# Block attention two heads at a time, with its table of position offsets made one block earlier

### What does this kernel compute?

```python
z = h @ P['od_w_in'][o]
q, k, v, u = _split(z, [dC, dC, dC, dD])
q = rmsnorm(q.reshape(B, L, H_C, HD_C), P['moba_gq'][o])
k = rmsnorm(k.reshape(B, L, H_C, HD_C), P['moba_gk'][o])
...
s = jnp.einsum('hqd,hqnkd->hqnk', qq, ksel).astype(jnp.float32) * scale
s = s + bias_t[hix[..., None], rel_bucket(rel)].astype(jnp.float32)
s = jnp.where(oo[..., None] & (rel >= 0), s, -jnp.inf)
p = jax.nn.softmax(s.reshape(H, qb, -1), axis=-1).reshape(s.shape)
return jnp.einsum('hqnk,hqnkd->hqd', p.astype(vsel.dtype), vsel)
```

### What does the change do?

Scores and values are issued for two heads together, alternating between them: the even head uses rows (or output columns) 0 to 63 of the array, the odd head 64 to 127. All engines now go pair by pair: scores of both, values of the pair before, transposes of both; VectorE does both scores and then both normalisations. The table of offsets is made after the first tile of the first feed-forward block, stored at once, and gathered before `od_in`; the temporaries move to the space of `ovt`, `osb`, `opt` and `ssc`. The matrices of the state-space part (`s5_matrices`) move from step 4 of the heads to step 7.

```diff
@@ make_plan
+    def attend_pairs(name, n, between):
+        for j in range(n // 2):
+            pair = (2 * j, 2 * j + 1)
+            order.extend([("S", name, i) for i in pair])
+            between(2 * j)
+            if j:
+                order.extend([("O", name, i - 2) for i in pair])
+            between(2 * j + 1)
+            order.extend([("PT", name, i) for i in pair])
+        between(n)
+        order.extend([("O", name, i) for i in (n - 2, n - 1)])
...
-            order.extend([("bx",), ("bs", 0), ("bs", 1)])
+            order.extend([("bs", 0), ("bs", 1)])
@@ GpSimd, ffn
+                if l == 0:
+                    drained(pool, ("bx",))
+                    pool.dma_start(A["bias_x"], bxs).then_inc(bx_stored, 16)
...
-            drained(pool, ("bx",))
-            pool.dma_start(A["bias_x"], bxs).then_inc(bx_stored, 16)
@@ ScalarE
+                for j in range(n // 2):
+                    pair = (2 * j, 2 * j + 1)
+                    for i in pair:
                         head_exp(name, i)
+                    after(2 * j)
+                    if j:
+                        for i in pair:
+                            head_out(name, i - 2, hd)
+                    after(2 * j + 1)
+                    for i in pair:
+                        head_turned(name, i)
...
             ffn(0)
             norm(norms.index(("mix", 1)))
+            bx = A["bias_x"]
+            act.wait_ge(bx_stored, 16)
+            act.dma_start(hank, bass.AP(tensor=bx.tensor, offset=bx.offset,
+                                        ap=[[1, 128], [512, H], [1, 384]])).then_inc(bias_in, 16)
...
             headnorm("moba", 8, T, 1.0 / HD, head_rows, meanwhile)
-            act.wait_ge(hn_done, hn_no[("moba", 4)] + 1)
-            act.dma_start(hank, ...
@@ TensorE
+            def scores_of_pair(name, j, q, k):
+                b = [open_(("S", name, 2 * j + p)) for p in range(2)]
+                for qt in range(2):
+                    for p in range(2):
+                        ps = slice(64 * p, 64 * p + 64)
+                        ins = mm(b[p][:, qt * L:(qt + 1) * L], q[ps, j, qt * 128:(qt + 1) * 128], k[ps, j, 0:L])
+                        if qt:
+                            close(ins, ("S", name, 2 * j + p))
+            def values_of_pair(name, j, vt):
+                _, ptb = att_buf[name]
+                b = [open_(("O", name, 2 * j + p)) for p in range(2)]
+                for p in range(2):
+                    drained(pe, ("PT", name, 2 * j + p))
+                for kt in range(2):
+                    for p in range(2):
+                        hh_ = 2 * j + p
+                        ins = mm(b[p][64 * p:64 * p + 64, 0:L], vt[:, kt, hh_ * 64:(hh_ + 1) * 64],
+                                 ptb[:, p, kt * L:(kt + 1) * L], kt == 0, kt == 1)
...
-                if i == 4:
+                if i == 7:
                     s5_matrices()
@@ VectorE
-                for i in range(n + 1):
-                    if i < n:
+                for j in range(n // 2):
+                    pair = (2 * j, 2 * j + 1)
+                    for i in pair:
                         scores(i)
-                    if i >= 1:
-                        normalise(i - 1)
-                    after(i)
+                    for i in pair:
+                        normalise(i)
+                    for i in pair:
+                        after(i)
...
-            wt = lambda i, n: place(TABTMP + i * 1024, NT, n)[0]
+            wt = lambda i, n: place((ovt_at, ovt_at + 1024, ovt_at + 2048, ssc_at)[i], NT, n)[0]
```

More of the change, by code:

```diff
@@ L164, in memory @@
         lin(f"wo{l}", KC, 4, 2048)
-    def attend(name, n, between):
-        for i in range(n + 2):
-            if i < n:
[L169 to L175, removed]
+    def attend_pairs(name, n, between):
[9 more added lines that the diff above has]
+        order.extend([("O", name, i) for i in (n - 2, n - 1)])
     def ffn(l):
-        lin(f"gu{l}", 2 * FT, 2, 2048, after=lambda m: m or order.append(("ss", "ffn", l)))
+        lin(f"gu{l}", 2 * FT, 2, 2048,
+            after=lambda m: m or order.extend([("ss", "ffn", l)] + [("bx",)] * (l == 0)))
         lin(f"down{l}", KC, 1, SLOTW)
@@ L254, in make_plan, with pages @@
     order.extend([("vt", 0), ("vt", 1)])
-    def pages(i, part):
-        if part:
-            return
+    def pages(i):
         if i == 0:
             order.append(("self",))
-        if i == 4:
+        if i == 7:
             order.extend([("s5ab", 0), ("s5ab", 1), ("s5k",)])
@@ L279, in value_pages @@
             order.append(("so", "moba", i // 2))
-    attend("moba", H, pages)
+    attend_pairs("moba", H, pages)
     for i in range(NT // 2):
@@ L583, in build @@
         hank, e = place(e, H, 384)
+        ovt_at = e
         ovt, e = place(e, 2, 512)
@@ L590, in build @@
         spt = [place(e + 512 * k, 4, 4, 32)[0] for k in range(4)]
+        ssc_at = e
         ssc, e = place(e, 2, 1024)
@@ L602, in build @@
         s0 = 16 * T
-        TABTMP = s0
         tmpy = zo[:, 0:4, :]
@@ L916, in samples_out, with attend_pairs @@
                 drain(f(dst[:, i // 2, :], bank(key)[:, :], ACT.Copy), key)
-            def attend(name, n, hd, after=None):
-                for i in range(n + 2):
-                    if i < n:
+            def attend_pairs(name, n, hd, after):
+                for j in range(n // 2):
+                    pair = (2 * j, 2 * j + 1)
+                    for i in pair:
                         head_exp(name, i)
[L922 to L926, removed]
-                        after(i)
+                    after(2 * j)
[5 more added lines that the diff above has]
+                        head_turned(name, i)
+                after(n)
+                for i in (n - 2, n - 1):
+                    head_out(name, i, hd)
             def head_exp_straight(name, i):
@@ L1220, in ffn @@
                 norm(n_)
+                if l == 0:
+                    copy_out(("bx",), bxs, bank(("bx",))[0:8, 0:512])
                 for i in range(FT + 2):
@@ L1257, in meanwhile @@
                 if i == 2:
-                    copy_out(("bx",), bxs, bank(("bx",))[0:8, 0:512])
                     for j in range(2):
@@ L1261, in _ @@
             headnorm("moba", 8, T, 1.0 / HD, head_rows, meanwhile)
-            bx = A["bias_x"]
-            act.wait_ge(bx_stored, 16)
-            act.wait_ge(hn_done, hn_no[("moba", 4)] + 1)
-            act.dma_start(hank, bass.AP(tensor=bx.tensor, offset=bx.offset,
-                                        ap=[[1, 128], [512, H], [1, 384]])).then_inc(bias_in, 16)
             def page_weights(k):
@@ L1319, in inputs_out @@
                     drain(f(xt5[:, i % 2, m, 1, :], b[:, 0:LS], ACT.Copy, scale=-1.0), key)
-            attend("moba", H, 64, beside_heads)
+            attend_pairs("moba", H, 64, beside_heads)
             for i in range(NT // 2):
@@ L1472, in transposes, with attend_pairs @@
                 end(ins)
[L1474 to L1483, removed]
+            def attend_pairs(name, n, q, k, vt, between):
+                for j in range(n // 2):
+                    scores_of_pair(name, j, q, k)
+                    between(2 * j)
+                    if j:
+                        values_of_pair(name, j - 1, vt)
+                    between(2 * j + 1)
+                    head_turn(name, 2 * j)
+                    head_turn(name, 2 * j + 1)
+                between(n)
+                values_of_pair(name, n // 2 - 1, vt)
+            def scores_of_pair(name, j, q, k):
[16 more added lines that the diff above has]
+                                 ptb[:, p, kt * L:(kt + 1) * L], kt == 0, kt == 1)
+                        if kt:
+                            close(ins, ("O", name, hh_))
             def head_scores(name, i, hd, q, k):
@@ L1871, in ffn @@
                         norm(norms.index(("ffn", l)))
+                    if m == 0 and l == 0:
+                        b = begin(("bx",))
+                        pe.wait_ge(relb_ready, 1)
+                        end(mm(b[0:8, :], relb[0:33, :], cst("hotx", 512, p=33)))
                 for m in range(KC):
@@ L1896, in _ @@
                 if m == 2:
-                    b = begin(("bx",))
                     pe.wait_ge(relb_ready, 2)
-                    end(mm(b[0:8, :], relb[0:33, :], cst("hotx", 512, p=33)))
                     for i in range(2):
@@ L2027, in value_pages @@
                             slot_done(ins, "pv", n + j // 2)
-            attend("moba", H, 64, zo[:, 0:4, :], zo[:, 4:8, :], ovt, pages)
+            attend_pairs("moba", H, zo[:, 0:4, :], zo[:, 4:8, :], ovt, pages)
             for i in range(NT // 2):
@@ L2190, in head_steps, with attend_pairs @@
                 return scores, normalise
-            def attend(name, n, hd, scale, after):
+            def attend_pairs(name, n, hd, scale, after):
                 scores, normalise = head_steps(name, hd, scale)
-                for i in range(n + 1):
```

(13 more changed lines are left out.)

### Where does the old version spend its time?

How to read it: one execution, slowest core, us unless ns; L and a number is a source line. 1 busy time by engine, 2 the same in 40 slices (tenths; PEclk the granted TensorE clock), 3 DMA queues, 4 the chain that set the end, 5 groups by cost and what they waited for, 6 DMA issues and landing times.

```text
span 1062.0 us, 21451 instructions
## 1 busy us (share of the span) xinstructions
PE 1005.8 (95%) x8612; PEld 891.3 (84%) x8612; DVE 711.4 (67%) x1519; ACT 429.7 (40%) x812; POOL 103.4 (10%) x204
## 2 busy tenths in 40 slices
PE   7997998999999999999999888898999999999996
PEld 5876986988897999999997564467899799999996
DVE  6865628763865789896647575478275578999552
ACT  3443225534664543445322102432266454444320
POOL 0010002311010012121000000000100001212100
PEclk9988999978999999999999997879999999999999
DMA  8331023521495454555444898855845445455531
GB/s 347 124 120 41 4 86 119 193 88 62 150 393 195 166 182 177 189 198 202 173 144 160 306 323 269 313 159 200 349 171 180 179 165 193 168 196 195 211 119 42
DMA packets 41573, 192.49 MB, mean 181 GB/s; under 512 B 4602, under 2 KB 5754, under 8 KB 24578
## 3 DMA queue, kind: packets, MB, share of 16 engines
q1 hardware_dynamic: 35858, 165.30, 44.4%
q0 software_dynamic: 4576, 24.25, 6.0%
q10 hardware_dynamic: 1040, 1.57, 0.4%
HBM read 183.74 MB, written 7.35 MB: 180 GB/s over the span
## 4 chain that ended last, share of the span: by engine, by line
PE 73%; issue 9%; DVE 9%; ACT 3%; SPq 2%; DMA 2%; POOL 0%; DVEq 0%; ACTq 0%; POOLq 0%
PE bank L1358 72%; DVE work L2080 3%; DMA ring<-in_pool_k 2%; PE bank L1361 2%; SPq L679 1%; DVE work L2083 1%; ACT work L838 1%; DVE ring_r L2080 1%; SPq L652 1%; ACT work_r L838 1%; DMA x<-in_x 1%; DVE work L2955 1%; DVE tmp L2083 0%; DVE sq L2080 0%; DVE mix_r L2080 0%
## 5 line engine op out<-in xcount | busy, mean ns | idle before, releaser
L1358 PE MATMUL bank<-h_r,ring_r 128*128 128x264 f32 (+1 forms) x896 | 237.7, 286 | 0.3 <-DVE ring_r L2080 0.3
L838 ACT ACTIVATE work_r<-ring 128x2048 fp32r<-128x2048 f32 (+1 forms) x60 | 125.1, 2089 | 191.0 <-PE bank L1358 191.0
L1358 PE MATMUL bank<-h_r,work_r 128*128 128x264 f32 x704 | 200.8, 285 | 0.0
L1358 PE MATMUL bank<-sq_r,work_r 128*128 128x264 f32 x704 | 199.9, 284 | 0.0
L2080 DVE TENSOR_TENSOR ring_r<-ring,work_r 128x2048 fp32r<-128x2048 f32 (+1 forms) x60 | 150.2, 2506 | 46.9 <-ACT work_r L838 46.9
L1358 PE MATMUL bank<-h,ring 128*128 128x264 f32 x736 | 175.2, 395 | 3.4 <-DMA ring<-in_od_in 3.4
L1358 PEld LDWEIGHTS bank<-h,ring 128*128 128x128 f32 x736 | 141.8, 194 | 31.0 <-issue 6.1
L1358 PEld LDWEIGHTS bank<-h_r,ring_r 128*128 128x128 f32 x896 | 162.5, 188 | 0.9 <-issue 0.6
L1358 PE MATMUL bank<-work_r,ring_r 128*128 128x264 f32 (+1 forms) x480 | 135.8, 283 | 0.0
L1358 PEld LDWEIGHTS bank<-sq_r,work_r 128*128 128x128 f32 x704 | 132.5, 188 | 0.1
L1358 PE MATMUL bank<-work_r 128*128 128x264 f32 x704 | 129.7, 285 | 3.0 <-DVE ring_r L2080 2.9
(11 more groups left out here) (277 smaller groups left out, 1328.0 us busy)
## 6 DMA issues: line engine op xcount, KB each, us to landing
ring<-in_gu SPq DMA_DIRECT2D x44, 1024.0 KB, 4.9
ring<-in_down SPq DMA_DIRECT2D x16, 1408.0 KB, 6.2
ring<-in_pool_k SPq DMA_DIRECT2D x64, 256.0 KB, 3.7
ring<-in_pool_v SPq DMA_DIRECT2D x64, 256.0 KB, 4.0
ring<-in_ev_in_a SPq DMA_DIRECT2D x8, 1024.0 KB, 6.6
ring<-in_ev_in_b SPq DMA_DIRECT2D x8, 1024.0 KB, 4.8
work<-in_cv POOLq DMA_DIRECT2D x8, 1024.0 KB, 18.1
ring<-in_od_in SPq DMA_DIRECT2D x8, 1024.0 KB, 5.7
```

The lines of the kernel that those rows point to most:

```text
L838: return nc.scalar.activation(out, in_, func, **k)
L1358: return nc.tensor.matmul(out, lhsT, rhs, start=start, stop=stop, skip_group_check=True)
```

### What were the times without the change?

| what | value |
|---|---|
| median of three runs | 1061.75 us (1061.21 to 1063.65) |
| the profiled execution, and its span | 1063.81 us, 1062.0 us |
| TensorE busy | 1005.8 us, 95% of the span |
| VectorE busy | 711.4 us, 67% |
| ScalarE busy | 429.7 us, 40% |
| chain that ended last, TensorE's share | 73% |
| mean granted clock of TensorE | 0.961 |

### What happened to the run time?

Change in run time: -1.1%.

The kernel after takes 1049.97 us (median of 4 runs, 1047.37 to 1054.48) against 1061.67 us for the kernel before on the same chip: a ratio of 0.9886, 95% interval 0.9862 to 0.9911, about 12.1 us less. The profiled execution took 1051.21 us, its span is 1049.4 us.

What follows compares the result with a forecast made beforehand. Transfers were taken to bound about 600 to 655 us, the heads through TensorE 655 to 698. Table 4, matmuls 4, waits 4, less 1 for VectorE's idling gave 11 us saved: 1050.5 us, between 1043 and 1059.

Steps and rivals of the forecast that it cites:

- about 4 us for the table: Before the projection: gathering the 1.57 MB offset table at about 556 us shortens the full-DMA stretch; about 4 us gained.
- about 7 for the pairs: In the heads: two per round on opposite array halves; 4 us from matmuls, 4 from waits, less 1 for VectorE.
- the saving in matmuls: In the heads: a pair costs what one head cost; 8.5 us of TensorE work goes, 4 us counted as gain.
- the waits: From 655 to 698 us: TensorE waits at each head for VectorE's normalised weights, 2.52 us at the worst.
- One reading in it: From about 600 to 655 us: transfers set the pace, with DMA engines full at 382 GB/s from 600 to 620.
- The 3 to 4 us forecast here: In the heads: one more head inside the wait for key pages and one latency chain per pair; 3 to 4 us.
- The strongest way to be slower: In the heads: pairs break the staggering, four waits of some 4 us; early gather delays projection's weights; about 1067 us; slower 0.08.
- the 1 us allowed for it: In each pair: VectorE has nothing to do between its scores and ScalarE's exponentials; about 1 us a pair lost.

### Why was the prediction right, and what of its reasons was not?

The forecast of 1050.5 us met a measured 1049.97. It came from two claims, about 4 us for the table and about 7 for the pairs, and both totals hold: each half run alone, the table took 0.43% off the time before (some 4.6 us) and the pairs 0.75% (some 8 us). Inside the second, the split does not: the saving in matmuls was larger than priced, the waits did not shrink, and two effects of the clock that had no term, some 3 us each, cancelled. That part of the hit is luck.

**The table: right.** The claim was that a gather of 1.57 MB, issued into a stretch in which the DMA engines were full, costs that stretch its own transfer time, 4.1 us, and costs nothing where TensorE never waits. With the gather alone put back, the wait of the projection for its weights rose from 0.77 to 2.49 us and the next wait for key pages from 0.98 to 3.04, and the kernel took 1056.39 us. With the early table alone and heads one by one it took 1058.25 us, 0.43% less than before. Where the gather now runs, TensorE was busy 17.00 us of the 17 from 553 to 570 us, as before. From the start of the projection to the last key pages it was 99.96 to 102.17 us in the six kernels with the early gather, 103.89 and 104.92 in the two with the late one. The Trainium skill, "DMA: Bandwidth & Descriptors", section "Issuing engines are not separate DMA queues", says that transfers started by different engines run on the same 16 DMA engines and interleave. The traces agree: with ScalarE's gather beside them, SyncE's weights for `od_in` took a median of 11.0 us to land, without it 7.8.

One reading in it was too wide. The prediction let the transfers set the pace from 600 to 655 us, but the DMA engines are full only to about 620; from 620 to 640 us they are busy 0.82 before and 0.75 after. There SyncE's queue sets the pace: loading the page numbers and issuing the last 32 key pages takes it 31.89 us before and 31.53 after, in which from 620 to 649 us it waited for TensorE 0.9 us before and not at all after, and in both kernels it stands in the chain that ended last. The early gather helps because this run of issues begins at 613.16 us instead of 618.63.

**The pairs: right in size, not in the split.** The prediction said that behind the key pages the heads set the pace through TensorE: two heads for the time of one, "8.5 us of TensorE work goes, perhaps half of it inside the stretch paced by transfers", so 4 us gained; and 3 to 4 us more from one head more in the wait for key pages and one chain of waits per pair. The stretch from the last key pages to the state-space part, in one profiled execution of each of the eight kernels (us; waits are the stretch less TensorE's busy time; work is busy time times the mean granted clock, an estimate of the time at full clock; the DMA share is the busy share of the DMA engines):

| kernel | stretch | waits | busy | clock | work | DMA share |
|---|---|---|---|---|---|---|
| before | 44.41 | 5.85 | 38.56 | 0.81 | 31.2 | 0.80 |
| early table, heads one by one | 44.50 | 5.84 | 38.66 | 0.81 | 31.3 | 0.79 |
| after | 33.91 | 5.62 | 28.29 | 0.85 | 24.0 | 0.94 |
| pairs, gather late | 33.55 | 6.87 | 26.68 | 0.90 | 24.0 | 0.95 |
| pairs, matmuls head after head | 33.30 | 5.08 | 28.22 | 0.85 | 24.0 | 0.97 |
| pairs, last values first | 35.91 | 7.24 | 28.67 | 0.86 | 24.7 | 0.94 |
| pairs, last key pages first | 32.73 | 6.43 | 26.30 | 0.95 | 25.0 | 0.98 |
| pairs, every matmul twice | 35.85 | 6.84 | 29.01 | 0.95 | 27.6 | 0.93 |

**The main cause: TensorE is busy for less time in the heads, 28.29 us instead of 38.56, and that is 10.27 of the 10.50 us.** By the estimate some 7.2 us of it are work that is gone and some 3.1 us a higher granted clock. The work fits two heads in the time of one: scores of a pair take 1.14 us, of a single head 1.10, and values and scores in the stretch fell from 15.7 to 8.1 us. One head of that was not saved but moved ahead of the stretch, scores of 1.10 us and transposes of 0.66; without it about 5.4 us of work are gone, where 4 were forecast for the matmuls.

**The waits: not shorter.** The prediction had TensorE waiting at each head for VectorE; in the kernel before there were two such waits, 3.2 us together, one of 1.8 us for ScalarE, and 0.8 us in which it waited for nothing that the profile shows. After, 0.9 us for ScalarE are left, but waits for value pages, 4.7 us, have come, and the sum is 5.62 us instead of 5.85. Nor is the head in the wait for key pages needed: with the last key pages put ahead of the second pair's scores, so that no head filled that wait, the stretch was 32.73 us and the kernel took 1050.72 us. The 3 to 4 us forecast here did not come from waits; the clock gave about as much.

**What the overlap is worth by itself stays open.** With every matmul of a pair issued twice, so that TensorE took 2.00 and 1.95 us for scores and values of a pair, the kernel took 1047.82 us, 0.9877 of before, where after it is 0.9886. In the stretch 3.6 us of work came back, but at a clock of 0.95 instead of 0.85, so the stretch grew by 1.9 us only. The time therefore does not need the overlap; what set the higher clock no run shows, and none held the clock while the overlap was taken away.

**A floor of the transfers is possible, not shown.** In all six kernels with pairs the DMA engines are busy 0.93 to 0.98 of the stretch at 324 to 345 GB/s, against 0.79 and 0.80 with heads one by one. That could be why doubled matmuls cost so little. Against it, the same engines moved 379 GB/s from 600 to 620 us; SyncE waited 8.5 us within the stretch of after for TensorE to free a slot of the ring; and with the matmuls head after head, TensorE waited for no page between 653.7 us and the state-space part at 680.15, only for ScalarE, and its stretch was as short. A kernel with fewer bytes of pages was not run.

**What was given back.** The stretches behind the heads are together 3.2 us longer (44.01 against 42.41 us for the state-space part, 322.30 against 320.71 for the rest), the former at a granted clock of 0.92 instead of 0.96. There too the work is the same, 38.82 x 0.92 = 35.7 us against 37.08 x 0.96 = 35.6; and in the rest `glu` alone, at 0.89 instead of 1.00, took 16.20 us instead of 14.51. With the matmuls doubled the clock stayed at 1.00 in the state-space part, which took 41.56 us. The prediction had no term for this; it made up for the heads' gaining 10.5 us where 7 were forecast.

**The strongest way to be slower did not come.** It was that pairs break the staggering and cost four waits of 4 us. VectorE does wait for ScalarE's exponentials, but 0.44 us a pair, below the 1 us allowed for it; and in the stretch of the heads no kernel with pairs has TensorE wait longer than 2.5 us for ScalarE or VectorE.

### What carries over to other kernels?

Look up the DMA share beside each stretch: a transfer that nothing needs soon should leave a stretch in which the DMA engines are full, and an estimate of what it brings back is its bytes over that stretch's rate. Before naming what shortened a stretch, split it into the waits of its busiest engine, its work (busy time times granted clock) and what the slow clock cost: here the list of waits changed completely and their sum did not. A run that puts work back to test a cause has to be split in the same way, since the clock can move with it. And when two stages change their clock, a forecast can meet the time with its terms wrong.

### What did the runs show of the hardware?

- Two heads' matmuls on opposite halves of the array overlapped whether they were issued alternately or all of one head and then all of the other: 1.07 us from the first to the next group in both, for work that takes one head alone about as long. The Trainium skill, "TensorE: Matmul & The Clock Gate", section "The mechanism" of the part on packing small matmuls, says that matmuls start and end strictly in program order. The four matmul instructions of one head alone took 1.10 us, so those of one head and only then those of the other would have taken well over 1.07 us, so the traces do not agree with that for matmuls on different halves; whether the order was changed on the way from the program to the array they don't show.
- More work for TensorE cost no time that can be seen: with the matmuls of the pairs doubled the kernel took 0.9877 of the time before (0.9856 to 0.9898), without 0.9886 (0.9862 to 0.9911). In the stretch of the heads the granted clock was 0.95 against 0.85. That the added matmuls raised it is not shown: with the key pages ahead of the second pair and no doubled work it was 0.95 too, and over whole executions the clocks overlap, 0.966 to 0.975 with doubled matmuls and 0.962 to 0.969 without.
- Issuing alone can set the pace of page loads: SyncE took 31.53 us for 32 pages of 256 KB, with the DMA engines busy 0.75 of the time from 620 to 640 us.
